# Both token halves of a weight slice multiplied in turn, in the merge's products

**Trace summary.** The page is one execution under the profiler, slowest core; times in us unless marked ns, Lnnn a source line. Parts: engine busy times, 40 slices in busy tenths (PEclk is TensorE's granted clock), DMA queues, the critical chain, the costliest instruction groups (busy, mean ns, idle before and its releaser), DMA issues.

```text
span 1563.6 us, 20645 instructions
## 1 busy us (share of the span) xinstructions
PE 1464.4 (94%) x7536; PEld 1251.3 (80%) x7536; DVE 817.5 (52%) x1251; ACT 450.0 (29%) x835; POOL 559.3 (36%) x269
## 2 busy tenths in 40 slices
PE   2498999999999999999999989999998999999997
PEld 2388888878888887988888788888876888888885
DVE  7994455648345563925656491475556111112665
ACT  7433222341422233232223323122323000001244
POOL 2643323235233232623223262323243334444551
PEclk9799999999999999999999999999998999999999
DMA  7621101105010112301111230100125111114442
GB/s 274 224 88 41 41 28 37 33 24 168 28 41 30 40 28 59 133 28 41 41 28 42 94 98 23 46 27 28 42 95 222 61 61 60 60 60 161 132 148 107
DMA packets 50141, 118.04 MB, mean 75 GB/s; under 512 B 20992, under 2 KB 21120, under 8 KB 50052
## 3 DMA queue, kind: packets, MB, share of 16 engines
q1 hardware_dynamic: 45960, 103.75, 19.7%
q10 hardware_dynamic: 2976, 9.06, 1.6%
q0 software_dynamic: 1120, 4.06, 0.9%
HBM read 101.42 MB, written 15.43 MB: 75 GB/s over the span
## 4 chain that ended last, share of the span: by engine, by line
PE 76%; DVE 14%; DMA 4%; issue 3%; ACT 2%; ACTq 0%; SPq 0%; DVEq 0%
PE banks L479 22%; PE banks L481 22%; PE banks L480 21%; DVE cv L923 2%; DVE s_crow L371 2%; PE banks L702 2%; PE banks L663 2%; PE banks L712 2%; PE banks L669 2%; DMA qm<-group_weights 1%; DMA softmax_stats<-st 1%; PE banks L650 1%; PE banks L661 1%; PE banks L721 1%; DVE cv L1067 1%
## 5 line engine op out<-in xcount | busy, mean ns | idle before, releaser
L479 PE MATMUL banks<-h_hi,whi 128*128 128x512 f32 x1152 | 461.3, 400 | 15.1 <-ACT qa L1244 7.5
L481 PE MATMUL banks<-h_hi,wlo 128*128 128x512 f32 x1152 | 451.6, 392 | 0.0
L480 PE MATMUL banks<-h_lo,whi 128*128 128x512 f32 x1152 | 450.9, 391 | 0.0
L574 POOL TENSOR_TENSOR whi<-wraw,zero 128x1024 fp32r<-128x1024 f32 x72 | 144.9, 2012 | 684.6 <-PE banks L481 646.7
L479 PEld LDWEIGHTS banks<-h_hi,whi 128*128 128x128 f32 x1152 | 217.9, 189 | 59.1 <-issue 15.3
L481 PEld LDWEIGHTS banks<-h_hi,wlo 128*128 128x128 f32 x1152 | 217.6, 189 | 46.7
L480 PEld LDWEIGHTS banks<-h_lo,whi 128*128 128x128 f32 x1152 | 217.9, 189 | 43.4
L576 POOL TENSOR_TENSOR wlo<-wraw,whi 128x1024 fp32r<-128x1024 f32 x72 | 195.0, 2708 | 5.7
L479 PE MATMUL banks<-whi,h_hi 128*128 128x256 f32 x512 | 146.1, 285 | 2.4 <-ACT v L792 2.4
L481 PE MATMUL banks<-whi,h_lo 128*128 128x256 f32 x512 | 145.5, 284 | 0.0
L480 PE MATMUL banks<-wlo,h_hi 128*128 128x256 f32 x512 | 145.5, 284 | 0.0
(11 more groups left out here) (245 smaller groups left out, 2336.7 us busy)
## 6 DMA issues: line engine op xcount, KB each, us to landing
wraw<-in_w_all SPq DMA_DIRECT2D x96, 512.0 KB, 3.3
s_wada<-in_w_ada_cols SPq DMA_DIRECT2D x16, 512.0 KB, 5.2
raw_lo<-in_x SPq DMA_DIRECT2D x8, 512.0 KB, 10.2
s_wada<-in_w_ada_gate SPq DMA_DIRECT2D x8, 512.0 KB, 3.3
qm<-group_weights SPq DMA_DIRECT2D x8, 512.0 KB, 4.6
mlstm_branch<-xc SPq DMA_DIRECT2D x8, 512.0 KB, 8.8
b_raw<-mlstm_branch SPq DMA_DIRECT2D x8, 512.0 KB, 6.7
merged<-num ACTq DMA_DIRECT2D x8, 512.0 KB, 2.7
```

Source lines behind the costliest of these rows:

```text
L479: t_.matmul(out, w_hi, x_hi, start=first, stop=False)
L480: t_.matmul(out, w_hi, x_lo, start=False, stop=False)
L481: return t_.matmul(out, w_lo, x_hi, start=False, stop=last)
L574: nc.gpsimd.tensor_tensor(hi, raw, zero[:].broadcast_to([P, D]), ALU.add).then_inc(pool_s, 1)
```

**Old kernel.**

| | before |
|---|---|
| measured, median of 3 | 1567.13 us |
| span of the profiled execution | 1563.6 us |
| TensorE busy (PE) | 1464.4 us, 94% |
| its weight loads (PEld) | 1251.3 us, 80% |
| VectorE (DVE) busy | 817.5 us, 52% |
| ScalarE (ACT) busy | 450.0 us, 29% |
| GpSimd (POOL) busy | 559.3 us, 36% |
| TensorE's share of the chain that ended last | 76% |

**Computes.**

```python
h = rms_norm(x, g_norm[l]) * (1.0 + scale) + shift
proj = h @ w_in[l]
xa, va, oa, za, ia, fa, qa, ka, vat, zb, ga, gb = jnp.split(proj, split_at, axis=-1)
...
y_m = (h_m * jax.nn.silu(za)) @ w_out_mlstm[l]        # 1024 x 1024 by 1024 x 1024
...
y_a = (o_a * jax.nn.silu(zb)) @ w_out_attn[l]         # 1024 x 512 by 512 x 1024
merged = jax.nn.sigmoid(ga) * y_m + jax.nn.sigmoid(gb) * y_a
x = x + gate * (merged @ w_out[l])
return rms_norm(x, g_final)
```

**Change tried.** In `product`, the loop over the two token halves goes inside the loop over the weight slices. For one slice both halves take the pass high by high, then both take high by low, then both take low by high, each half in its own bank. Both banks must be free before the first pass, and both halves are finished by the last two passes. The number of passes, their operands and, for each bank, their order are the same.

```diff
@@ -1191,13 +1191,20 @@
             pe.wait_ge(w_split, at + (SPLIT0 + 1))
             for h in range(2):
                 bank_free(h)
-                for k in range(kn):
-                    if x_done is not None and h == 0:
-                        pe.wait_ge(x_done, k0 + k + 1)
-                    mm = three_pass(nc.tensor, ps[:, 2 * j + h, :], whi[:, l % 2, k * P:(k + 1) * P], wlo[:, l % 2, k * P:(k + 1) * P],
-                                    x_hi[:, k0 + k, h * HALF:(h + 1) * HALF], x_lo[:, k0 + k, h * HALF:(h + 1) * HALF],
-                                    k == 0, k == kn - 1)
-                mm.then_inc(proj, 1)
+            for k in range(kn):
+                if x_done is not None:
+                    pe.wait_ge(x_done, k0 + k + 1)
+                hi, lo = (w[:, l % 2, k * P:(k + 1) * P] for w in (whi, wlo))
+                to = [ps[:, 2 * j + h, :] for h in range(2)]
+                tok = [slice(h * HALF, (h + 1) * HALF) for h in range(2)]
+                for h in range(2):
+                    nc.tensor.matmul(to[h], hi, x_hi[:, k0 + k, tok[h]], start=(k == 0), stop=False)
+                for h in range(2):
+                    nc.tensor.matmul(to[h], hi, x_lo[:, k0 + k, tok[h]], start=False, stop=False)
+                for h in range(2):
+                    mm = nc.tensor.matmul(to[h], lo, x_hi[:, k0 + k, tok[h]], start=False, stop=(k == kn - 1))
+                    if k == kn - 1:
+                        mm.then_inc(proj, 1)
```

**Effect.** Change in run time: +0.5%.

| | before | after |
|---|---|---|
| median of 5 runs | 1567.13 us | 1574.05 us (1571.6 to 1575.61) |
| span of the profiled execution | 1563.6 us | 1569.9 us |
| TensorE busy | 1464.4 us | 1468.1 us |
| weight loads | 1251.3 us, 7,536 of them | 1253.6 us, 7,536 of them |

The ratio is 1.005, with a 95% interval of 1.0035 to 1.0065: slower by 5.5 to 10 us, a real loss but well under 2%. The forecast was 1573.5 us, in a range of 1566 to 1578 us.

A forecast was written before the change was run, and what follows sets the result against it. TensorE was taken to bound the merge; 0.5, 3.5 and 1.5 us summed to 5.5 us, some 1572.6 us, or 1575.5 us with the half clock (four in ten). Forecast 1573.5 us, range 1566 to 1578 us.

The forecast's parts named there:

- No gain in the pace: Merge passes on TensorE: as many passes at one clock, following each other every 0.23 us as before, so no gain.
- counter-forecast: Merge passes: step cut from 0.227 to 0.213 us, giving back 18 us, ending near 1555 us; chance of faster 0.1.
- Later handovers are free in the loop: Merge loop: a gate pair lies between products, so the readers have time and the later first half costs nothing.
- Three places are left, and the first costs 0.5 us: Gate product that waited for ScalarE at 1189 us: now waits for both sigmoids, about 0.5 us more.
- The handover from tile 6 to tile 7 costs 3.5 us: Between branch tiles 6 and 7: TensorE ends while four products and a 0.8 us sum pass on VectorE, 3.5 us.
- Four in ten for 3 us of half clock: After the new 3.5 us wait: chance 0.4 that it brings the half clock, the restart costing about 3 us more.
- The finish costs 1.5 us: Last tile's first half reaches the finish after 3.2 us, half hidden by the gate row's passes: 1.5 us more.

**Why the prediction was right in its total, and where its steps failed.**

**The main cause.** The change makes a product's first half ready at its last pass and not half-way. In the branch products of tiles 6 and 7, which follow each other directly, that put five VectorE operations between two products of TensorE: it waited 4.5 us and then ran 14 passes at the half clock (0.50 granted rather than 1.00), 2.6 us more. The finish came another 1.7 us later, since it waits for the last tile's first half. Against these 8.8 us stands a gain of 2 to 3 us at the merge's start. With the new order in the products of these two tiles alone the kernel took 1575.78 us against 1565.85 us; with the new order everywhere but there, it took 1563.99 us.

**"No gain in the pace."** Right. Two passes start in 0.45 us before and after, with 7,536 weight loads in both profiles. The counter-forecast, that alternating banks or one slice for four passes cuts the step to 0.213 us and gives 18 us back, was shown wrong by the trace.

**"Later handovers are free in the loop."** Right. With 28 of the 32 products in the new order, those of the loop among them, the kernel stood 1.9 us under the kernel before. That gain is the start's; in the loop its trace has 0.2 us of waiting in all.

**"Three places are left, and the first costs 0.5 us."** This step failed. It counted the places where TensorE already stood, and left out the merge's very first product, which was free to start in the old order only because it needed one bank. Waiting for both banks holds it for 5.3 us, behind a ScalarE operation that itself waits 10 us for VectorE; the half clock after it adds 2.4 us. The step also took TensorE's existing stop of 7.5 us before the fourth gate product, at 1182 us, as fixed. It went away, and the 2.5 us of half clock behind it too, since the new 7.7 us were spent in time in which TensorE would have stood anyway, and no slow passes followed. The net was a gain: with the new order in the gate products of tiles 0 and 1 alone the kernel took 1563.5 us against 1565.85. With the old order and just the wait for both banks at the first product it took 1561.11 against 1564.36 us; in the profiles the merge up to the gate row was 3.4 us shorter, of which 2.5 us are the slow passes that no longer follow the stop. At most 0.9 us (an estimate from the same profiles) come from the sigmoids for which TensorE had stood. They hang on VectorE's last products of the attention head, and these on the GpSimd splits that ran beside them: the last of them took 3.31 us beside a split and 1.23 us without. The Trainium skill, page "SBUF — State Buffer", section "Who interferes with whom", says that a VectorE instruction with two SBUF inputs contends with a GpSimd instruction that reads SBUF; the two durations agree with it.

**"The handover from tile 6 to tile 7 costs 3.5 us."** The mechanism was right, the size was 4.5 us. The chain was VectorE's five operations as named, but the sum between them took 1.75 us, not 0.8: a GpSimd split ran from 1446.32 to 1447.58 us beside it. Before, the later sum had been the slow one (1.55 us), and it lay behind the reads, off the path. A duration read from one place had been taken to another place with another neighbour.

**"Four in ten for 3 us of half clock."** This was the chance that the wait between tiles 6 and 7 brings the half clock once more. It came in both traces that had the wait, with 2.6 and 1.7 us, and in neither kernel that waited 1.3 or 1.6 us there. But the wait was 4.5 us and not the 3.5 us for which the chance was given, so the runs don't show whether it was too low. The 3 us were a little too much: the stop from which they were taken had itself cost 2.5 us in slow passes. The page "TensorE: Matmul & The Clock Gate" of the Trainium skill, section "What's actually happening", says that the number of slow passes at a kernel's start varies from run to run; here, in mid-kernel and in two different kernels, 14 and 12 passes were slowed behind equal waits of 4.46 us.

**"The finish costs 1.5 us."** Right: 1.7 us, with 1.5 us of them seen as a wait for GpSimd.

**The total.** Forecast 1573.5 us, measured 1574.05 us. That closeness is luck: the tail cost 8.8 us in the profile, and 9.9 us by the medians when it was changed alone, rather than the 5 to 8 us foreseen, and an unforeseen gain of 2 to 3 us at the start took it back.

**What to carry to other kernels.**

Interleaving two accumulations turns two staggered finishes into one late one, and makes the start need both banks: look at the first product, the last one, and any two that share banks with nothing between them; elsewhere in this merge it was free. Where neighbouring passes with the same weights already started no closer than others, more passes from the same weights brought nothing. A wait ahead of a known stop is paid out of that stop, and where its slow passes fit in as well, the stop's own slow passes are saved, as here; so no existing stop should be held fixed in a sum. And a duration taken from a row belongs to its neighbours too.

**What the runs showed of the hardware that was not expected.**

- A single added wait of 4.9 us on the bounding engine made the kernel faster, ratio 0.9971 (0.9961 to 0.9981), because the wait and its 14 slow passes, 7.7 us together, lay ahead of a stop of 7.5 us, which vanished together with its own 12 slow passes.
- The same VectorE operation on 128 x 1024 elements in SBUF took 1.23 us alone and 2.6 to 3.3 us beside GpSimd (lines 1069 and 1070), and the low half of a GpSimd split took 2.4 us alone and 3.3 to 4.0 us beside VectorE; VectorE's products with a bank as one input took 0.67 to 0.69 us, also beside a split (at 1445.28 us in the kernel before, with a split from 1444.52 to 1446.92 us).
- The long VectorE operations ended about their own length after the GpSimd operation beside them, as if they had started only then: line 1070 at 1178.73 us, where the split ended at 1177.64 us and 1.23 us make 1178.87 us; the sum between tiles 6 and 7 of the kernel after at 1448.13 us, where the split ended at 1447.58 us and 0.69 us make 1448.27 us.
- The cost of a wait before tile 7 grew faster than its length: 1.3 and 1.6 us cost about their own length, 4.5 us cost 6.2 and 7.1 us in two traces, as the granted clock fell to the 1.2 GHz level during or just after it. In one the clock was down before TensorE restarted (0.56 in the stretch of 1448 to 1450 us); in the other it still stood at 1.00 from 1452 to 1454 us, past the restart at 1453.41 us, and fell then.
